# A pass's tokens gathered with the one-hot choice as stationary operand, copied out as rows, and transposed on PE between the last two down units

**Trace summary.** One profiled execution on the slowest core, in us unless ns is written; L12 is line 12 of the kernel. 1 busy time (PEld: TensorE's weight loads), 2 busy tenths in 40 slices (PEclk: granted clock), 3 DMA queues, 4 the chain that ended last, 5 costly groups with the idle time before them and its releaser, 6 DMA issues.

```text
span 1511.7 us, 21805 instructions
## 1 busy us (share of the span) xinstructions
PE 1447.1 (96%) x7435; PEld 1224.3 (81%) x7435; DVE 1176.9 (78%) x1367; ACT 972.7 (64%) x1183; POOL 50.7 (3%) x94
## 2 busy tenths in 40 slices
PE   8999999998768799999999999999999999999997
PEld 8885899997746688888888888888888888888885
DVE  3883454444554699899899899989989989998996
ACT  1144344434443487788788787878878878887874
POOL 1050000001020000000000000000000000000000
PEclk9999999999858799999999999999999999999999
DMA  9502555553402499899999989989999999999991
GB/s 306 179 1 70 191 185 192 176 191 125 140 15 71 161 382 364 328 368 366 341 347 373 388 308 372 383 315 374 365 339 360 361 346 356 362 386 318 377 368 68
DMA packets 190305, 416.44 MB, mean 275 GB/s; under 512 B 6743, under 2 KB 39631, under 8 KB 190254
## 3 DMA queue, kind: packets, MB, share of 16 engines
q1 hardware_dynamic: 189150, 412.79, 76.1%
q0 software_dynamic: 960, 2.93, 0.8%
q10 hardware_dynamic: 144, 0.04, 0.0%
HBM read 413.90 MB, written 1.84 MB: 275 GB/s over the span
## 4 chain that ended last, share of the span: by engine, by line
PE 93%; DVE 3%; ACT 1%; DMA 1%; POOL 1%; issue 1%; SPq 0%; POOLq 0%; DVEq 0%; ACTq 0%
PE bank L904 78%; PE bank L845 4%; PE bank L868 3%; PE bank L1105 2%; PE bank L891 2%; PE bank L1141 2%; PE bank L1153 1%; DVE wl L1322 1%; PE bank L1028 1%; POOL R L519 0%; DMA R<-in_conv_dw_w 0%; DVE R L1398 0%; DVE small L1405 0%; DVE low L1333 0%; PE bank L800 0%
## 5 line engine op out<-in xcount | busy, mean ns | idle before, releaser
L1322 DVE TENSOR_TENSOR wl<-ring,wh 128x1024 fp32r<-128x1024 f32 x758 | 906.0, 1221 | 116.6 <-ACT wh L627 78.6
L627 ACT CAST wh<-ring 128x1024 fp32r<-128x1024 f32 x758 | 788.5, 1053 | 205.6 <-PE bank L904 205.2
L904 PE MATMUL bank<-wh,low 128*128 128x512 f32 (+1 forms) x1856 | 581.2, 392 | 1.4 <-DVE low L1505 1.4
L904 PEld LDWEIGHTS bank<-wh,low 128*128 128x128 f32 x1856 | 345.0, 189 | 70.0 <-DVE low L1505 1.6
L904 PE MATMUL bank<-wl,low 128*128 128x512 f32 x896 | 350.1, 391 | 0.0
L904 PE MATMUL bank<-wh,ath 128*128 128x512 f32 x536 | 210.2, 392 | 3.0 <-DVE wl L1322 3.0
L904 PE MATMUL bank<-wl,ath 128*128 128x512 f32 x536 | 209.4, 391 | 0.0
L904 PE MATMUL bank<-wh,atl 128*128 128x512 f32 x536 | 209.4, 391 | 0.0
L904 PEld LDWEIGHTS bank<-wl,low 128*128 128x128 f32 x896 | 168.6, 188 | 36.0
L904 PE MATMUL bank<-high,wh 128*128 128x256 f32 x432 | 123.9, 287 | 6.9 <-DVE low L1333 4.9
L904 PE MATMUL bank<-high,wl 128*128 128x256 f32 x432 | 123.5, 286 | 0.0
(11 more groups left out here) (194 smaller groups left out, 1033.2 us busy)
## 6 DMA issues: line engine op xcount, KB each, us to landing
ring<-in_moe_w_gate SPq DMA_DIRECT2D x112, 1024.0 KB, 6.6
ring<-in_moe_w_up SPq DMA_DIRECT2D x112, 1024.0 KB, 7.0
ring<-in_moe_w_down SPq DMA_DIRECT2D x112, 1024.0 KB, 6.9
ring<-in_conv_pw_w SPq DMA_DIRECT2D x12, 1024.0 KB, 10.9
ring<-in_ffd_w_gate SPq DMA_DIRECT2D x11, 1024.0 KB, 5.3
ring<-in_ffd_w_up SPq DMA_DIRECT2D x11, 1024.0 KB, 5.3
ring<-in_ffd_w_down SPq DMA_DIRECT2D x11, 1024.0 KB, 4.9
ring<-in_w_q SPq DMA_DIRECT2D x4, 1024.0 KB, 5.0
```

The lines of the kernel that those rows point to most:

```text
L627: sa.copy(wh[:, place(n, h), :], ring_half(n, h)).then_inc(wh_ready, 1)
L904: mm = pe.matmul(out_bank, lhs, rhs, start=start and n == 0, stop=stop and n == 2, **kw)
L1322: ve.tensor_tensor(wl[:, place(n, h), :], ring_half(n, h), wh[:, place(n, h), :].bitcast(F32), ALU.subtract).then_inc(wl_ready, 1)
```

**Starting point.**

| | before |
|---|---|
| time, median of 3 runs (lowest to highest) | 1516.25 us (1514.68 to 1516.73) |
| the profiled execution: time, span of its trace | 1513.42 us, 1511.7 us |
| PE busy in the span | 1447.1 us, 96% |
| DVE busy | 1176.9 us, 78% |
| ACT busy | 972.7 us, 64% |
| share of PE in the chain that ended last | 93% |
| idle time of PE before the expert matmuls (line 904, wh by low) | 1.4 us |
| idle time of ACT before its casts (line 627), of it until PE | 205.6 us, 205.2 us |
| mean of one cast of a half on ACT, of one subtraction on DVE | 1053 ns, 1221 ns |

**Reference program.**

```python
# layer 1 ends in a mixture of experts: 256 tokens, D_MODEL 1024, 8 experts of width 3584, top 2
def moe_swiglu(h, router_w, router_b, w_gate, w_up, w_down):
    ...
    combine = jnp.sum(jax.nn.one_hot(top_i, N_EXPERTS, dtype=jnp.float32) * gates[..., None], axis=1)
    out = jnp.zeros_like(t)
    for e in range(N_EXPERTS):
        out = out + combine[:, e:e + 1] * swiglu(t, w_gate[e], w_up[e], w_down[e])
```

**Modification.**

`gather` makes 8 matmuls of 512 columns, with `pick` stationary, in place of 32 of 128 columns with the token parts stationary. The result has one token in each partition, so ACT copies it to the new tile `xg_rows` (`take_rows`), and PE transposes it in 8 pieces (`gather_T`) into the banks that `take_xg` reads, as before. In a pass `gather_T` stands between the two units of the last `expert_out`. On ACT and DVE the split of the first of these units moves ahead of the split of the activation (`act_high`, `act_low`). The first gather, ahead of the passes, is made in the same new way.

```diff
+            def take_rows(i):
+                for half in range(2):
+                    sa.wait_ge(rows_done, 2 * i + half + 1)
+                    sa.copy(xg_rows[:, half * HALF:(half + 1) * HALF], PB[5 + half][:, :]).then_inc(rows_ready, 1)
...
+                high_parts(expert_at["d", EB - 1, 0], i)
                 act_high(i, EB - 1)
-                split_high(i, "d", EB - 1)
+                take_rows(i + 1)
+                high_parts(expert_at["d", EB - 1, 1], i)
                 take_xg(i + 1)
...
+            take_rows(0)
             take_xg(0)
...
             def gather(i):
                 pe.wait_ge(slots_ready, i + 1)
+                for half in range(2):
+                    for t in range(TT):
+                        for n, part in enumerate((hnh, hnl)):
+                            mm = pe.matmul(PB[5 + half][:, :], pick[:, t, :],
+                                           part[:, t, half * HALF:(half + 1) * HALF],
+                                           start=(t == 0 and n == 0), stop=(t == 1 and n == 1))
+                    mm.then_inc(rows_done, 1)
+
+            def gather_T(i):
                 for q in range(2):
+                    pe.wait_ge(rows_ready, 2 * i + q + 1)
                     for k in range(4):
                         ch = (4 * q + k) * P
-                        for t in range(TT):
-                            for n, part in enumerate((hnh, hnl)):
-                                mm = pe.matmul(PB[5 + q][:, k * P:(k + 1) * P], part[:, t, ch:ch + P], pick[:, t, :],
-                                               start=(t == 0 and n == 0), stop=(t == 1 and n == 1))
+                        mm = pe.transpose(PB[5 + q][:, k * P:(k + 1) * P], xg_rows[:, ch:ch + P], ident[:, :])
                     mm.then_inc(gathered, 1)
...
                 gather(i + 1)
-                expert_out(i, EB - 1)
+                expert_out(i, EB - 1, (0,))
+                gather_T(i + 1)
+                expert_out(i, EB - 1, (1,))
...
             gather(0)
+            gather_T(0)
...
+                low_parts(expert_at["d", EB - 1, 0], i)
                 act_low(i, EB - 1)
-                split_low(i, "d", EB - 1)
+                low_parts(expert_at["d", EB - 1, 1], i)
```

More of the change, by code:

```diff
@@ L121, in trunk @@
         gate_slot = sb("gate_slot", [P, 1])
+        xg_rows = sb("xg_rows", [P, D])
         X = sb("X", [P, TT, D])
@@ L284, in trunk @@
         slots_ready = sem("slots_ready")
+        rows_done = sem("rows_done")
+        rows_ready = sem("rows_ready")
         gathered = sem("gathered")
@@ L1122, in expert_in, with expert_out @@
                         mm.then_inc(halves_used, 1)
-            def expert_out(i, b):
+            def expert_out(i, b, parts_of=range(2)):
                 pe.wait_ge(atl_ready, i * EB + (b + 1))
-                for part in range(2):
+                for part in parts_of:
                     n = expert_at["d", b, part]
```

**Predicted.** It took PE to bound the kernel in the expert passes. 4.3 us from the passes and 1.2 us from the first gather sum to 5.5 us off 1516.25 us: 1511.0 us predicted, between 1508.0 and 1514.5 us.

**After the run.** Run time stayed within half a per cent, down by 0.47%.

| | before | after |
|---|---|---|
| time, median of 5 runs (lowest to highest) | 1516.25 us (1514.68 to 1517.73) | 1509.18 us (1507.53 to 1510.78) |
| the profiled execution: time, span | 1513.42 us, 1511.7 us | 1509.18 us, 1507.4 us |

The ratio of after to before is 0.9953, with a 95% interval from 0.9938 to 0.9967: the kernel became 7.1 us faster. One execution of the first experiment took 5124.04 us and is left out of its ratio.

What follows compares the result with a forecast made beforehand.

Steps and rivals of the forecast that it cites:

- its mechanism in the passes: Expert passes: PE runs without a gap, so what it is spared counts while ACT and DVE stay ahead; 0.81 us each.
- Two terms: The forecast's two gains: 4.3 us from the eight passes and 1.2 us from the first gather, ahead of them.
- The passes: 4.3 us forecast: Eight expert passes: seven gain 0.5 us each, the last, with no next gate unit, 0.8 us; 4.3 us together.
- PE spared 0.81 us a pass: Gather in each pass: 3.52 us of matmuls removed, 1.83 us of matmuls and 0.88 us of transposes added.
- the size of this wait, 0.3 us: Next pass's first gate matmul: its operands ready near 1373.4 us, PE done near 1373.1 us, so PE waits some 0.3 us.
- a slip: End of a pass: PE through with the down units at about 1373.1 us rather than 1374.2 us.
- ACT's two new copies: Passes: with the late transposes, might delay second down and next gate units over 1 us; about 1518.5 us, slower chance 0.07.
- the late transposes: End of a pass: tokens reach `take_xg` only after the transposes, near 1370.1 us, where ACT began at 1369.48 us before.
- The down units: on time, as forecast: Last two down units of a pass: first one's split fits into idle 4.82 and 3.58 us, so they start on time.
- The first gather: 1.2 us forecast: Gather ahead of the passes: at most 1.9 us gained, less if the clock rises no earlier; counted as 1.2 us.
- 1.9 us as the most that could be won: First gather at half clock: 7.07 us becomes 5.2 us with 8 matmuls at 0.43 and 8 transposes at 0.22 us.

Runs made afterwards that it cites:

- the first experiment: The kernel after with only the first gather, ahead of the passes, put back to the old 128-column products: 1513.55 us, ratio to before 0.9979.

**Why the prediction was right, and which of its terms were mis-sized.**

The prediction said 1511.0 us, 5.5 us less by its sum; measured were 1509.18 us, 7.1 us less. Its direction held, and so did its mechanism in the passes: where PE is never idle, the products that it is spared come off the time. Two terms were mis-sized, by 0.9 us too much and by 2.3 us too little. It is luck that the errors have opposite signs, so that the forecast lies only 1.8 us from the measured time.

**The main cause.** The old gather moved 32 x 128 = 4096 columns through PE and loaded stationary operands 32 times; the new one moves the same 4096 columns in 8 products. The 32 take 3.52 us at full clock (granted 1.00), 0.11 us each; the 8 take 1.84 us, 0.23 us each, and the 8 transposes 0.87 us. So at 128 columns a product was not held by its columns, since four times as many took only twice as long. The Trainium skill, TensorE: Matmul & The Clock Gate, section LDWEIGHTS (loading the stationary operand), gives a load P / 1.2 ns for P columns, which makes an estimate of 107 ns for 128. The pitch of 0.11 us of the short products agrees with it, but the profile lists each of their loads with 0.19 us, more than the pitch, so the listed loads overlap, and no run shows that it is the load which holds a short product.

Of the 7.1 us, 3.4 us come from the passes (0.85 us that PE is spared in each of eight, less 0.49 us of a new wait in seven) and 3.5 us from the first gather, ahead of them.

**The passes: 4.3 us forecast, 3.4 us measured.** The prediction had PE spared 0.81 us a pass; in the last pass, which has no next gate unit, 0.85 us came off. It also foresaw that the tokens, which now reach ACT only behind the transposes, would hold back the first gate matmul of the next pass. The step that was off is the size of this wait, 0.3 us. A pass became only 0.36 us shorter (123.63 to 123.27 us); with the splits put in an order that fills the idle time of ACT and DVE the wait is gone and a pass takes 122.78 us. So PE had been spared 0.85 us, and the wait cost 0.49 us. The profile lists it as 0.19 us, but the matmul starts 0.35 us late, and from its start to the first product behind the 24 gate matmuls it is 5.58 us, 5.44 us without the wait.

The 0.3 us rested in part on a slip: PE was put through with the down units 1.1 us sooner (1373.1 for 1374.2 us) where it was spared 0.81 us. The first gate matmul started at 1374.07 us before; 0.81 us less is 1373.26 us, only some 0.15 us ahead of the 1373.4 us at which its weights were put.

ACT's two new copies, named beside the late transposes as what might make the kernel slower, are not in the chain: behind them and the casts of the second down unit ACT stood idle for 0.70 us until the transposes were done. With the new gather in the passes alone the kernel took 1513.55 us where that before took 1516.72 us.

**The down units: on time, as forecast.** In the chain their matmuls follow the shorter gather and the transposes without a wait. Moving the splits of the first down unit ahead, without the new gather, left the kernel at 1517.06 us and its seven passes at 865.40 us, as before. Whether the new gather needs this move is not shown, as no run has it with the old order.

**The first gather: 1.2 us forecast, 3.5 us measured.** This is the term that failed most. The prediction took 1.9 us as the most that could be won and cut it for fear that the clock would rise no sooner; that a sooner clock would also shorten the matmuls behind the gather was no term of its sum. The way from the first product to the first gate matmul took 8.46 us in three traces with the old gather, and 6.62, 6.64 and 6.91 us with the new one. That its 1.8 us come so near to 1.9 us is in part luck: in the chain of the whole change only four of the eight transposes lie (0.87 us where some 1.8 us were counted), but the 8 products took 3.75 us, not 3.4 us, and DVE has two subtractions there, 1.33 us where one took 0.70 us.

Then the clock rose sooner: 4.8 to 5.4 us behind the start of the new gather, in three traces of three, and 12.0 to 12.9 us behind that of the old one, in three of three. So the 48 matmuls after it took 11.2 us where they had taken 12.8 to 13.2 us. With the new gather at the start alone the kernel took 1513.54 us, as much under the kernel before as with the passes alone.

**What to carry to other kernels.**

Where PE bounds the time, look for products with few columns and a fresh stationary operand for each: with the same columns in fewer and longer products the gather and its transposes cost 2.7 us in place of 3.5 us. A shorter PE step lets PE run into the engines that feed it, so follow each of them to the next product: here the wait for tokens that came late took back 0.49 of the 0.85 us, and another order of the same splits returned it. A wait of PE can be worth more than its listed length (0.19 us listed, 0.35 us between the starts): take the distance of the starts around it.

**What the runs showed of the hardware.**

The old first gather kept PE busy without a gap for 7 us (32 products of 128 columns, 2.00 of 2.00 us busy in each stretch inside it) and the granted clock stayed at 0.50, that is 1.2 GHz, through all of it; it rose only among the 512-column products that followed. With 8 products of 512 columns and 8 transposes it rose 4.8 to 5.4 us behind their start. So a busy PE in the profile did not settle when the clock rose. The two forms differ in their products, in the transposes and in when PE pauses behind them; no run takes these apart, and what the chip looks at is not shown. The Trainium skill, TensorE: Matmul & The Clock Gate, section Part 1: The HAM clock gate (the "warmup" mystery), says that the slow clock is the default and that activity releases it; the six traces agree as to that (granted 0.50 ahead of the gather, where PE was partly idle, and 1.00 behind it), and show besides that these two forms of the same gather were not released alike.
